# The order of the projection groups of a block in a hybrid attention and retention layer

**Trace summary.** How to read it: one execution, slowest core, us unless ns; L and a number is a source line. 1 busy time by engine, 2 the same in 40 slices (tenths; PEclk the granted TensorE clock), 3 DMA queues, 4 the chain that set the end, 5 groups by cost and what they waited for, 6 DMA issues and landing times.

```text
span 3418.6 us, 79503 instructions; the slowest of 8 cores (3375.6 to 3418.6 us)
## 1 busy us (share of the span) xinstructions
PE 3134.7 (92%) x21056; PEld 1836.2 (54%) x21056; DVE 1536.0 (45%) x4221; ACT 1692.7 (50%) x3464; POOL 815.8 (24%) x1384
## 2 busy tenths in 40 slices
PE   4899999989999999979999998999989999998998
PEld 3556565655555555534446555655555556554443
DVE  4545544444444444534433444444445454544222
ACT  4655554545454555544424555555545455555222
POOL 0122222122222121323331212121213122213233
PEclk8999999999999999989999999999999999998999
DMA  7524242424233251347674242424242425223564
GB/s 186 135 45 90 50 88 49 80 54 77 58 62 75 48 106 30 79 133 237 232 194 98 53 88 45 97 50 90 46 90 51 91 50 105 50 57 78 181 192 138
DMA packets 189410, 321.19 MB, mean 94 GB/s; under 512 B 84480, under 2 KB 131072, under 8 KB 172160
## 3 DMA queue, kind: packets, MB, share of 16 engines
q0 software_dynamic: 27648, 117.45, 20.4%
q1 hardware_dynamic: 161344, 198.65, 19.1%
HBM read 345.14 MB, written 88.34 MB: 127 GB/s over the span
## 4 chain that ended last, share of the span: by engine, by line
PE 72%; ACT 8%; DMA 7%; issue 7%; DVE 4%; POOL 1%; DVEq 1%; ACTq 0%; SPq 0%; POOLq 0%
PE pb L1136 16%; PE pb L1082 16%; PE pb L1225 12%; PE pb L1077 11%; PE pb L1097 3%; PE pb L1120 3%; PE pb L1106 3%; PE pb L1110 3%; DMA xa<-xp 2%; DMA rt<-rope 2%; DMA kvp<-stage 1%; ACT e L1297 1%; ACT tg L1280 1%; ACT tg L1278 1%; ACT a L1309 1%
## 5 line engine op out<-in xcount | busy, mean ns | idle before, releaser
L1297 ACT ACTIVATE e<-pb 128x512 f32<-128x512 f32 (+3 forms) x640 | 340.4, 532 | 1039.3 <-PE pb L1097 585.5
L1136 PE MATMUL pb<-w,hT 128*128 128x384 bf16 (+1 forms) x4224 | 771.5, 329 | 42.7 <-DVE stage L1430 10.2
L1082 PE MATMUL pb<-hT,w 128*128 128x512 bf16 (+1 forms) x3584 | 741.9, 355 | 1.3 <-DVE xg L1448 1.2
L1136 PEld LDWEIGHTS pb<-w,hT 128*128 128x128 bf16 (+1 forms) x4224 | 399.8, 99 | 312.4 <-issue 70.1
L1077 PE MATMUL pb<-w,hT 128*128 128x256 bf16 x4096 | 500.2, 278 | 12.0 <-DVE hT L1407 8.3
L1082 PEld LDWEIGHTS pb<-hT,w 128*128 128x128 bf16 x3584 | 313.1, 98 | 331.4 <-issue 14.4
L1225 PE MATMUL pb<-w,yl 128*128 128x512 bf16 (+1 forms) x2112 | 472.4, 385 | 4.6 <-DVE etf L1573 4.6
L1077 PEld LDWEIGHTS pb<-w,hT 128*128 128x128 bf16 x4096 | 404.0, 100 | 93.7 <-issue 16.9
L1303 ACT ACTIVATE sp<-e 128x512 bf16<-128x512 f32 (+3 forms) x640 | 362.0, 566 | 136.2 <-ACT e L1297 101.2
L1612 POOL TENSOR_TENSOR qk<-ra 128x128 bf16<-128x128 f32 (+1 forms) x264 | 153.4, 581 | 984.8 <-DVE ra L1506 944.4
L1225 PEld LDWEIGHTS pb<-w,yl 128*128 128x128 bf16 (+1 forms) x2112 | 208.6, 100 | 254.0 <-issue 22.6
(11 more groups left out here) (138 smaller groups left out, 3731.9 us busy)
## 6 DMA issues: line engine op xcount, KB each, us to landing
w<-w_in POOLq DMA_DIRECT2D x128, 512.0 KB, 12.2
xa<-xp SPq DMA_DIRECT2D x32, 1024.0 KB, 8.2
kvp<-stage SPq DMA_DIRECT2D x128, 256.0 KB, 3.4
uc<-kvc POOLq DMA_DIRECT2D x32, 1024.0 KB, 11.1
xe<-xp SPq DMA_DIRECT2D x32, 1024.0 KB, 6.0
yp<-xe SPq DMA_DIRECT2D x32, 1024.0 KB, 5.2
rt<-rope SPq DMA_DIRECT2D x264, 64.0 KB, 2.4
yd<-yb SPq DMA_DIRECT2D x128, 128.0 KB, 2.0
```

The lines of the kernel that those rows point to most:

```text
L1082: i = pe.matmul(bk[:, 0:n], lhsT=wx, rhs=M.hT[:, dc, t0:t0 + n], start=st, stop=sp)
L1136: i = pe.matmul(M.pb[u.b][0:n, 0:384], lhsT=M.hT[:, dc, t0:t0 + n], rhs=wt[:, dc, 0:384], start=dc == 0, stop=dc == NDC - 1)
L1297: act.activation(out=e[:, c0:512], in_=M.pb[u.b][:, c0:512], func=AF.Exp).then_inc(S["ex"], 1)
```

**Old kernel.**

| what | value |
|---|---|
| time, median of 3 runs | 3403.55 us (3400.88 to 3409.15) |
| profiled execution, its own time | 3420.13 us |
| its span on the slowest core | 3418.6 us |
| spans of the 8 cores | 3375.6 to 3418.6 us |
| granted TensorE clock, mean of the slowest core | 0.972 |
| VectorE / ScalarE / GpSimd busy | 1536.0 / 1692.7 / 815.8 us |
| groups of k and v, L1077 | 4096 matmuls, 500.2 us busy |
| gate, q and retention gate groups, L1082 | 3584 matmuls, 741.9 us busy |
| retention projection, L1136 | 4224 matmuls, 771.5 us busy |

**Reference program.**

```python
h = rms_norm(xp, norm_pre[l])
q_sb, k_sb, v_sb, gate_sb, q_r, k_r, v_r, gate_r = project(h, w_in[l], pos_p)
...
z = jnp.einsum('bqhd,bkhd->bhqk', q, k) * (HEAD_DIM ** -0.5)
log_beta = jax.nn.log_sigmoid(z)
log_keep = jnp.where(strict, jax.nn.log_sigmoid(-z), 0.0)
later = lax.cumsum(log_keep, axis=3, reverse=True) - log_keep
a = jnp.where(strict, jnp.exp(log_beta + later), 0.0)
o_sb = jnp.einsum('bhqk,bkhd->bqhd', a, v)
...
y_sb = head_rms_norm(o_sb, g_sb) * jax.nn.silu(gate_sb)
```

**Patch.** The order of the groups of a prompt block changes for heads 1 to 7. Before it is k/v first half, k/v second half, gate, turn of k, q. After it is k/v first half, gate, k/v second half, q, turn of k. Head 0, whose input tiles are normed along the way, and the sample block keep their order.

```diff
     for sub in range(2):
         yield from norm.upto(tb * 4 + sub * 2 + 1)
         use = yield from group(P, w, seq, h, tb, "kv", 32, 0.109, sub)
...
         yield 0.44
+        if not sub and h:
+            yield from fm("g")
     P.at[("v", seq, h, tb)] = kv
-    yield from fm("g")
+    if h:
+        yield from fm("q")
+    else:
+        yield from fm("g")
     use = P.bank(BP)
     P.at["kr"] = kt = P.add("ktr", inc="ktr", d=dict(kv=kv), use=use)
     s = P.add("kev", inc="kev", d=dict(kt=kt, war=P.at.get(("kTr", par, tb))), seq=seq, h=h, tb=tb, use=use)
     P.at[("k", seq, h, tb)] = s
     use.end = [("kev", s)]
     yield 0.22
-    yield from fm("q")
+    if not h:
+        yield from fm("q")
```

**Forecast.** The prediction took TensorE to bound the kernel, busy in 3134.7 of 3418.6 us. It summed 3403.6 us, minus 12 us gained on eviction waits, plus 5 us for the block's tail, to about 3397 us, range 3376 to 3417 us.

**Outcome.** Slower: a run takes 1.0% more time than it did.

The changed kernel takes 3440.86 us (median, 3438.48 us the lowest), against 3406.35 us for the kernel before on the same chip. The ratio is 1.0104 with a 95% interval of 1.0081 to 1.0127, so it is slower by about 35 us. Runs with one die at a lower clock are left out of all ratios here; they are why some medians look high.

What follows compares the result with a forecast made beforehand.

Steps and rivals of the forecast that it cites:

- 0.20 for slower: Whole kernel: the chance given to a result slower by over 0.3%, beside 0.38 for faster and 0.42 for within 0.3%.
- moves work and removes none: Blocks of four tiles, from the second head on: the same matmuls, copies and transfers run, only in another order.
- it can act only on TensorE's idle time: TensorE, whole kernel: the change can touch only its idle time, about 284 us, much of it belonging to other parts.
- nothing else grows: Rest of the block: casts of k keep a whole group as cover, stage buffers the same reuse distance; no cost charged.
- The gain of 12 us from spreading VectorE's bursts: TensorE's waits for evictions of these groups, about 31 us: the gate's group between k and v takes back 12 us.
- all the copies that the prediction counted: TensorE's waits for stage (10.2 and 1.4 us), xg (6.7 and 1.2), kbf (2.6), q (5.2 and 3.6): about 31 us.
- other stages: Idle time the order can't touch: 48.1 us before the turns of xn, 48.3 us of score matmuls waiting for a.
- The charge of 5 us for kT behind q: Block's tail: kT's copy follows q's on VectorE, so scores following at once wait for both; 5 us slower.
- The cover for the cast of k: Between the second half of k and its turn: the casts of k keep one whole group as cover.
- The strongest way to slower: Scores follow most of 56 moved blocks at once: some 0.4 us each adds 22 us; with nothing won, 3426 us.

**Why the prediction was wrong.**

The prediction was 3397 us with 3376 to 3417 us as the range and 0.20 for slower; measured were 3440.86 us and 1.0104 (1.0081 to 1.0127). The main cause is a side effect of the planner that the prediction did not look for: the gate's last step emits every pending step of an attention head norm at once. With the gate's group one group earlier it does so for 41 steps instead of 11. With the forcing taken out and the changed order kept, the kernel took 3398.64 us, 0.9964 (0.9939 to 0.9990) of the kernel before.

- That the change "moves work and removes none" held: the instructions are the same. That it can act only on TensorE's idle time held for the larger part. Between the changed kernel and the one without forcing, 33 of the 44 us on core 7 are idle time of TensorE, and 11 are longer busy time, which the prediction left out. Behind a stop of 1.99 us the granted clock was 0.50 for some 3 us, and twelve matmuls took 3.79 us instead of 2.75; of the 3.0 us lost at that slot 1.6 were waiting and 1.4 the clock.
- The failed step is the one that took the change to move just the groups it names ("nothing else grows"), and so put this term at nothing. It measured about 42 us: so far do the changed kernel and the one without forcing lie apart (3440.86 and 3398.64 us). Laid side by side, the two lose it at the 14 places where two or three steps are forced at once: these add up to 42.3 to 43.7 us on each of four cores. The gate's group drags deferred work along: its sigmoid on ScalarE and, by `product`, the head norm on all engines. The square then stands behind the gate's three ScalarE passes and its matmul with ones right behind it in TensorE's list. For the closing products of these norms VectorE waited 99.0 us for the norm's Exp, against 49.8 us before and 17.7 us with the forcing taken out.
- The gain of 12 us from spreading VectorE's bursts was not found. The wait for stage at the retention projection rose from 10.2 to 16.8 us, and is still 12.8 us without forcing. TensorE's waits for all the copies that the prediction counted (stage, xg, kbf, q) and for kT make 31.6 us before and 38.7 us without forcing, both on core 7: xg fell by 4.8 us, but stage rose by 3.5 us. Against this the scores' wait for ScalarE's attention weights (a), which the prediction gave to other stages, fell from 49.2 to 34.8 us. Without forcing, the changed order is at 0.9964 and the old one at 0.9976 of the kernel before: no difference that these runs resolve.
- The charge of 5 us for kT behind q can be neither confirmed nor refuted by the times: with this part of the change alone the kernel took 3408.21 us, 0.9998 (0.9976 to 1.0019), and that leaves room for 5 us. The waits for the copies of q and kT grew by 9.7 us in that kernel (core 7).
- The cover for the cast of k was rightly seen. With the gate moved alone, and so no group between the second half of k and its turn, the kernel took 3509.06 us, 1.0270, and TensorE waited 58.8 us for the cast; in the whole change it was 1.6 us.
- The strongest way to slower, 56 times 0.4 us of kT's copy, named 3426 us and was not the way: in the changed kernel (core 7) the scores wait for kT in one place, 3.9 us.

The forcing costs by itself too. Put into the order of before at 16 norms, it made the kernel slower by 0.59% (1.0039 to 1.0079). That is less per place than in the changed kernel, mostly 1.3 to 1.7 us against about 3; in the place looked at, no gate passes stand ahead of the square. Forcing only where the last step alone was pending gave 1.0000 (0.9977 to 1.0023) in the changed order, so the larger part of the loss comes from the 14 places where two or three steps were forced. With the forcing taken out of the order of before, the kernel was at 0.9976 (0.9943 to 1.0010), so its own 11 steps cost little, if anything. What stays open is the exact share of the five single steps, what it adds that a forced matmul with ones also claims its bank earlier, and why two of them (slots 486 and 526 of the 640) gave time back.

**What to carry to other kernels.**

In a kernel whose engines walk one planned list in order, a group does not move alone: read what is emitted with it and what it forces out, and count that in both lists before trusting a sum of waits. An in-order engine is hurt by a step whose input is a long way off, whatever the step itself costs, so between a step and its successor on another engine there should be other work. A buffer rule should force only the reader that really holds the buffer.

**What the runs showed of the hardware.**

An engine other than TensorE can pass on a stall that is longer than any of its instructions: VectorE stood 5.94 us in front of a product of 0.69 us, and TensorE waited 3.78 us for a bank that a copy of 0.17 us freed behind it. The Trainium skill, in "PSUM — Partial Sum Buffer", Engine vs sequencer instructions, says that the queues of ScalarE, VectorE and GpSimd are strictly first in, first out; that stretch agrees.
